# A new sequence of the experts in a mixture-of-experts stage: another table of ranks

### What is the reference?

```python
logits = xf @ w_router + b_router
top_val, top_idx = lax.top_k(logits, TOP_K)      # 4 of 32
top_w = jax.nn.softmax(top_val, axis=-1)
...
def expert_block(args):
    xb, e = args
    gate = xb @ w_gate[e] + b_gate[e]            # each matrix 1024 x 1024, float32
    up = xb @ w_up[e] + b_up[e]
    gate = jnp.minimum(gate, SWIGLU_LIMIT)
    up = jnp.clip(up, -SWIGLU_LIMIT, SWIGLU_LIMIT)
    glu = gate * jax.nn.sigmoid(SWIGLU_ALPHA * gate)
    return ((up + 1.0) * glu) @ w_down[e] + b_down[e]
...
y = zeros.at[tok_sorted].add(rows * w_sorted[:, None])
```

### What does the change do?

The table `seat` is filled from a list of arithmetic runs (first position, step, number, first rank), ten instructions instead of six, and two waits count them.

```diff
-                for part, base in enumerate((16, 24, 0, 8)):
-                    bits = seat[:].rearrange("p (a b c d) -> p a b c d", a=2, b=2, c=2)[:, :, :, :, part]
-                    nc.gpsimd.iota(bits, pattern=[[-1, 2], [2, 2], [4, 2]], base=base + 1, channel_multiplier=0,
+                for at, step, n, rank0 in SEATING:
+                    nc.gpsimd.iota(seat[:, at:at + step * (n - 1) + 1:step], pattern=[[1, n]], base=rank0, channel_multiplier=0,
                                    allow_small_or_imprecise_dtypes=True).then_inc(pk, 1)
-                pool.wait_ge(pk, 10)
-                nc.gpsimd.memset(seat[:, 0:1], float(E - 1)).then_inc(pk, 1)
-                nc.gpsimd.memset(seat[:, 13:14], 17.0).then_inc(pk, 1)
...
-                        dve.wait_ge(pk, 12)
+                        dve.wait_ge(pk, 6 + len(SEATING))
...
-                        dve.wait_ge(slots_s, 15)
+                        dve.wait_ge(slots_s, 9 + len(SEATING))
...
+SEATING = ((0, 1, 1, 31), (3, 4, 6, 0), (26, 3, 2, 6), (5, 4, 5, 8), (4, 4, 6, 13), (6, 4, 5, 19), (1, 1, 2, 24), (27, 1, 2, 26),
+           (30, 1, 2, 28), (25, 1, 1, 30))
```

### What does the profiler show before the change?

How to read it: one execution, slowest core, us unless ns; L and a number is a source line. 1 busy time by engine, 2 the same in 40 slices (tenths; PEclk the granted TensorE clock), 3 DMA queues, 4 the chain that set the end, 5 groups by cost and what they waited for, 6 DMA issues and landing times. The chain is left out here.

```text
span 1783.9 us, 27255 instructions
## 1 busy us (share of the span) xinstructions
PE 1556.9 (87%) x10155; PEld 889.7 (50%) x10156; DVE 767.5 (43%) x1545; ACT 370.0 (21%) x758; POOL 109.3 (6%) x199
## 2 busy tenths in 40 slices
PE   6998798899899999777998988979879989899795
PEld 4775585587466676573343343443433433434333
DVE  1455333244551002475345373473542643734626
ACT  3225112111141100222122121121221211212202
POOL 0211030120100600100000000000000000000000
PEclk8899999899899999887999999999989999999997
DMA  9453116412148343209999999999999999999991
GB/s 316 151 176 107 48 48 226 151 48 61 46 135 301 104 140 143 95 1 378 380 382 426 424 426 424 414 425 426 415 426 422 413 425 413 425 426 415 426 424 58
DMA packets 115090, 494.63 MB, mean 277 GB/s; under 512 B 9947, under 2 KB 27548, under 8 KB 65831
## 3 DMA queue, kind: packets, MB, share of 16 engines
q1 hardware_dynamic: 115034, 493.85, 69.4%
HBM read 487.39 MB, written 6.43 MB: 277 GB/s over the span
## 5 line engine op out<-in xcount | busy, mean ns | idle before, releaser
L766 PE MATMUL ps_mix<-hT,ring 128*128 128x320 f32 x896 | 260.3, 447 | 12.4 <-ACT cbuf L673 6.7
L766 PEld LDWEIGHTS ps_mix<-hT,ring 128*128 128x128 f32 x896 | 173.7, 197 | 91.3 <-issue 15.1
L1934 PE MATMUL ps_moe<-ring,hT_moe 128*64 128x512 f32 x672 | 151.2, 607 | 3.3 <-ACT hT_moe L1870 3.3
L1934 PE MATMUL ps_moe<-ext,xg 128*64 128x512 f32 x672 | 151.9, 610 | 0.4 <-DMA ext<-in_w_gate 0.4
L1934 PE MATMUL ps_moe<-ring,xg 128*64 128x512 f32 x672 | 147.1, 594 | 0.0
L2113 DVE TENSOR_SCALAR hid<-ps_moe 128x256 f32<-128x256 f32 (+1 forms) x96 | 48.8, 509 | 161.9 <-PE ps_moe L1880 112.6
L1911 PE MATMUL ps_moe<-ring,hT_moe 128*32 128x256 f32 x1216 | 83.4, 416 | 32.1 <-DMA ring<-in_w_down 25.9
L1911 PE MATMUL ps_moe<-ring,xg 128*32 128x256 f32 x1216 | 81.7, 417 | 24.5 <-DMA ring<-in_w_up 18.0
L1934 PEld LDWEIGHTS ps_moe<-ring,hT_moe 128*64 128x64 f32 x672 | 54.1, 140 | 92.7 <-issue 92.3
L2090 DVE TENSOR_TENSOR work<-work,ps_moe 128x640 f32<-128x640 f32 x128 | 99.2, 816 | 1.4 <-PE ps_moe L1950 0.3
L1934 PEld LDWEIGHTS ps_moe<-ext,xg 128*64 128x64 f32 x672 | 47.9, 141 | 94.2 <-issue 92.6
(11 more groups left out here) (409 smaller groups left out, 2144.4 us busy)
## 6 DMA issues: line engine op xcount, KB each, us to landing
ext<-in_w_gate SPq DMA_DIRECT2D x128, 1024.0 KB, 17.0
ring<-in_w_up SPq DMA_DIRECT2D x128, 1024.0 KB, 17.2
ring<-in_w_down SPq DMA_DIRECT2D x128, 1024.0 KB, 14.3
ring<-in_w_in SPq DMA_DIRECT2D x18, 2048.0 KB, 8.3
ring<-in_w_ada SPq DMA_DIRECT2D x12, 2048.0 KB, 10.9
ext<-in_state_gdn_rec SPq DMA_DIRECT2D x8, 512.0 KB, 7.0
out_rec_sample<-ext SPq DMA_DIRECT2D x8, 512.0 KB, 6.0
ring<-in_w_branch_b SPq DMA_DIRECT2D x2, 2048.0 KB, 8.7
```

The costliest lines, as they stand in the source:

```text
L766: last = nc.tensor.matmul(out, ring[:, place(i), k, P * j:P * j + P], rhs[:, k, :], start=k == 0, stop=k == NC - 1)
L1934: ends = [nc.tensor.matmul(ps[MID * a:MID * a + MID, bank + blk, :], lhs(blk, c), w[:, k, HALF * a:HALF * a + HALF], start=c == 0 and not ...
```

### What were the times without the change?

| what | value |
|---|---|
| median of 3 runs | 1786.86 us (1786.63 to 1788.79) |
| profiled execution: its own time, its span | 1785.6 us, 1783.9 us |
| busy share of the span: PE, DVE, ACT, POOL | 87%, 43%, 21%, 6% |
| DMA rate, slices 18 to 20 of 0 to 39 (803 to 937 us) | 378, 380, 382 GB/s |
| DMA rate, slices 21 to 38 (937 to 1739 us) | 413 to 426 GB/s |
| DMA rate, last slice (1739 to 1784 us) | 58 GB/s |
| weight pieces of gate, up, down | 128 of 1024 KB each |
| matmul records of one product, blocks of 64 (L1934) | 672, 594 to 610 ns each |
| matmul records of one product, strips of 32 (L1911) | 1216, 400 to 417 ns each |

### Faster or slower?

The edit saved 1.6% of the run time.

The kernel after takes 1759.99 us (median, 1756.60 to 1761.15) against 1786.74 us before (1786.14 to 1788.79), four runs of each: a ratio of 0.9836 with a 95% interval of 0.9813 to 0.9859. The profiled execution after took 1756.6 us with a span of 1754.9 us; that of before had a span of 1783.9 us, so the two traces are 29.0 us apart.

What follows compares the result with a forecast made beforehand. From 0.81 ms on, the transfer of the experts' weights was taken to bound the kernel. 1786.9 - 10 (end) - 3 (start) was given as about 1773.5 us, range 1766 to 1781.

Steps and rivals of the forecast that it cites:

- The end: Behind the last byte of weights: two small experts at the table's end instead of one, estimated 10 us less.
- The start: At the first large expert: one more small expert ahead and a small one behind save 3 of 9.3 us lost.
- The other side, 1801 us: Large experts at 23, 26, 29: each stalls the transfer 9 us, less 13 gained, about 1801 us; slower given 0.05.

### Why was the prediction right on the direction and wrong on the size?

**The main cause is how far TensorE lies behind the transfer when a large expert begins, and when the weights end.** The weights of one expert take 29.6 us at 425 GB/s, and the buffers hold those of one expert. The first large expert took TensorE 49.4 us in the kernel before (most others 50.5 to 51.1), a middle one 25.9, a small one 20.5 directly behind a large one and 17 to 18.5 further on, where it did not wait for weights (the forecast took some 20 for each). So a large one adds about 20 us to the lag, a middle one takes off 3.7 and a small one 9 to 12. The lag cannot grow beyond what the buffers hold: where the transfer stalled at a large expert, it was 11.8 MB or 27.7 us ahead when that expert ended, the most that the traces show (an estimate from the bytes moved). What would go beyond that stalls the transfer; what is left at the end is paid behind the last byte. The new table pays little at either place: 9.0 us came back at the first large expert and 11.9 behind the last byte. From the first product of the experts to the last byte of weights the kernel went from 937.9 to 926.3 us, and from there to the end from 42.8 to 30.9 us.

**The end: forecast 10 us, measured 11.9.** Before, the last large expert and one small one stood at the end, and the last product ended at 1755.1, 14.0 us behind the last byte. After, with two small ones there, it ended at 1726.1, 2.1 us behind it. The further small expert gave back 9.1 us (20.5 us of work against 29.6 of transfer). The last one was 3.1 us shorter as well (15.1 us to the end of its products against 18.2). Before, it stood directly behind the large one: it waited 1.80 us for that one's rows, and its next product ran at a granted clock of 0.67, between the levels of 0.50 and 1.00 (1.2 and 2.4 GHz), and took 5.3 us instead of 3.66. After, this fell to the small expert ahead of it (1.80 us, 0.68, 5.35 us). With one small expert put between the others and the last large one, so that only one stood behind it, the stretch behind the last byte was 41.9 us again and the kernel took 1774.0 us, with the same small expert last. This part of the forecast holds, a little undersized.

**The start: forecast 3 us, measured 9.** This is the step that failed. The forecast saw the transfer lose 9.1 us (9.3 by its own sum) at the first large expert and the middle one behind it, and put down without a working that one more small expert ahead and a small one behind would save 3 us of them. It did not count where TensorE stood. By the bytes moved, the transfer was 6.4 MB or 15.0 us ahead when the first large expert began (18.96 MB moved from 800 to 852.38 us, less 12.58 of the expert before it); 15.0 + 19.8 is 7.1 more than 27.7, and the other 2 us were lost during the middle expert. After, with one more small expert ahead, TensorE had to wait for pieces, the transfer was 1.9 MB or 4.6 us ahead, and with the large one's 50.5 us it came to 25.6, under 27.7: the whole loss went, 424 and 423 GB/s in the same stretch. These leads are estimates from the rates of stretches. Other runs part the two: with one more small expert ahead and the middle one still directly behind, 2.0 of the 9.1 us were lost, so the small expert ahead alone was worth 7.1. The queue of the transfer shows the stall; its issues of pieces (start, length, line, tiles, count) in the kernel before, at the first large expert:

```profile
871.18 11.06 SPq L208 DMA_DIRECT2D ring<-in_w_up  x4
890.18 10.85 SPq L208 DMA_DIRECT2D ring<-in_w_down  x4
```

and in the kernel after:

```profile
884.92 11.06 SPq L208 DMA_DIRECT2D ring<-in_w_up  x4
905.07 10.85 SPq L208 DMA_DIRECT2D ring<-in_w_down  x4
```

Between the fourth piece of one matrix and the first of the next, the queue waited about 8 us before and 9 after; the wait is no shorter. Before, the pieces already issued were all in by 888, and nothing moved until 891 (311 GB/s in 886 to 887, 139 in the next microsecond, then 0 for three); after, enough was still under way to last through it (401 to 434 GB/s in each microsecond of 885 to 892). With the large expert put back one position earlier, and small experts behind it, the transfer lost 9.9 us in that stretch and the kernel took 1767.9 us: the middle expert is not needed for the stall.

**Left out of the sum: small dips at the later large experts.** In the kernel before, the transfer also dips to 408 to 415 GB/s over 40 us at five of the later large experts, four of which have a middle one directly behind them: 6.0 us together. In the kernel after, such dips (405 to 423 GB/s) come to 3.7 us. With the middle experts put directly behind the large ones, and both ends as in the kernel after, first product to last byte grew by 3.4 us. But the order alone does not make these dips. In the table of before with only its two ends changed, three of the four places with a middle expert directly behind a large one ran at 424 GB/s, where the kernel before had 408 to 412; and with the first large expert put one position earlier, and the experts from the fifth position on as in the kernel after, the dips came to about 1.0 us instead of 3.7. So the 2.3 us between the two traces cannot be put down to the new places of the middle experts; what makes the dips stays open. The forecast had nothing for them.

**What is not explained.** The end, the start and the dips add up to 11.9 + 9.0 + 2.3 = 23.2 us, and the two traces show 23.5 for the stage of the experts. The other 5.4 us between the traces lie ahead of the experts: their first product came at 803.2 us before and at 797.8 after. Four further kernels with other tables, whose earlier work is the same, had it at 797.2, 801.9, 801.3 and 795.7, the earliest with the table code of before. So this start moves by 7 us from execution to execution with no order by table. The two traces settle that it is not the change: GpSimd's writes of the table already begin 5.4 us apart, first in the kernel before, then in the kernel after (start, length, line, tile, shape, count; the tile goes by the name xs in the trace):

```profile
746.53 0.56 POOL L1540 IOTA xs<- 32x8 f32 x4
```

```profile
741.13 1.02 POOL L1539 IOTA xs<- 32x1 f32 x10
```

The forecast's own terms add up to 1773.9 us, not 1773.5. The medians differ by 26.8 us, 3 us more than the stage of the experts shows; whether that is this spread or something of the change is open. Without those 3 us the measured time would still lie below the forecast range.

**The other side, 1801 us, did not come.** It supposed that large experts three positions apart, with two small ones between, stall the transfer each time. Between the last two large ones the small ones took 20.6 and 17.1 us and gave back 21.5 us, all that the large one of 51.1 us had added; 1640 to 1720 ran at 422 to 426 GB/s, since the lag at the first of the three was small. The fear was right where less is given back: in the old table with only its ends changed, one middle and one small expert stood between two large ones (25.9 and 18.1 us at the first place, 15.2 us given back), and the transfer lost 4.9 and 4.6 us at the two places.

The rate of 425 GB/s bounds all of this: 31 experts of 12.58 MB take 918 us, and the kernel after needs 926.3 from its first product on, of which the first 4 us are spent before a piece is free. The Trainium skill (HBM Reference, Specifications) says that a core that streams alone measures about 425 GB/s, bounded by its 16 DMA engines; the trace agrees, with 425 to 426 GB/s in most stretches of 40 us.

### What carries over to other kernels?

Where a transfer of equal pieces feeds work of unequal length, keep an account of the lag: add for each item its work less its transfer, never below zero, and compare it with what the buffers hold (here 27.7 us of the 29.6 in practice) at each long item and with zero at the end. Put so much short work ahead of the first long item that the consumer waits for data there, enough between two long ones to take back what one adds, and end on short items until the lag is gone. Averages hide this: both kernels keep TensorE busy for about 87 to 88% of the span, and the losses lay mainly in one stretch of 40 us and in the last 43.

### What did the runs show that was not expected?

The first two experts are small, yet TensorE took 49.2 us for them before (803.18 to 852.38) and 49.1 after (797.78 to 846.90), instead of twice 20. Part is the clock: behind an idle time of 3.57 us, the first product of the first expert ran at a granted clock of 0.50 (the 1.2 GHz level) and took 6.3 us, against 3.66 at full clock. Part is idle time in the second expert, the first turn of the loop, which the profile puts down to no wait at all; in the kernel after:

```profile
820.92 3.66 PE L1907 MATMUL ps_moe<-ext,xg 128*32 128x256 f32 x64 [1.66 <-issue]
827.01 2.36 PE L1907 MATMUL ps_moe<-ring,xg 128*32 128x256 f32 x39 [1.43 <-issue]
832.43 1.70 PE L1907 MATMUL ps_moe<-ring,xg 128*32 128x256 f32 x25 [3.06 <-issue]
839.01 0.70 PE L1973 MATMUL ps_moe<-ident,hid 128*128 128x128 f32 x2 [3.98 <-issue]
```

That is 10.1 us, and 8.7 at the same four places before; the small expert after it, at 846.90, has 0.16. This is a large part of the lag that the first large expert met. The trace shows instructions being fetched there. The queue for instructions moved four blocks, some 16 KB each, in the second expert of the kernel after (820.92 to 846.90; packets, MB, share):

```profile
q8 instruction: 4, 0.07, 1.0%
```

One block each falls into 818 to 820 (just ahead of that expert), 824 to 826, 830 to 832 and 836 to 838, ahead of the ends of the four waits; the block in 841 to 843 has no such wait behind it. In 850 to 910 and in 920 to 1700 no block moved, and no later wait put down to "issue" is above 0.7 us. In the first expert, too, blocks were fetched, but it shows no such wait. The Trainium skill (Runtime: NRT & Kernel Launch, Instruction fetch mechanics) says that a taken branch to code outside the small fetch window makes the engine wait for a DMA of that code; waits of this kind at the first turn of a loop with three widths of code would fit. The trace agrees in the time of these four fetches; that they cause the waits is not shown, for no run took them away.
